# Adding stage of a mixture-of-experts kernel: narrow blocks spread from 64 rows instead of 96

**Trace summary.** How to read it: one execution, slowest core, us unless ns; L and a number is a source line. 1 busy time by engine, 2 the same in 40 slices (tenths; PEclk the granted TensorE clock), 3 DMA queues, 4 the chain that set the end, 5 groups by cost and what they waited for, 6 DMA issues and landing times.

```text
span 1460.5 us, 34988 instructions
## 1 busy us (share of the span) xinstructions
PE 1424.4 (98%) x13979; PEld 822.0 (56%) x13979; DVE 720.8 (49%) x1440; ACT 382.1 (26%) x670; POOL 217.9 (15%) x448
## 2 busy tenths in 40 slices
PE   9999999999999999999999999999999999999997
PEld 6998989977874345344443444434444344443444
DVE  6767999968646335233252332523325233342334
ACT  4634323345423022211112111121112211122114
POOL 1000000000014322121121211212112121122000
PEclk9999999999999999999999999999999999999998
DMA  3322333141238899999999999999999999999991
GB/s 141 107 71 104 116 116 115 64 177 76 102 129 324 328 419 417 417 424 422 421 424 423 424 423 423 425 423 425 422 425 423 422 424 422 426 421 424 426 409 62
DMA packets 45845, 459.54 MB, mean 315 GB/s; under 512 B 10177, under 2 KB 10690, under 8 KB 15458
## 3 DMA queue, kind: packets, MB, share of 16 engines
q1 hardware_dynamic: 37538, 450.74, 74.7%
q0 software_dynamic: 8256, 8.08, 1.6%
HBM read 456.37 MB, written 4.43 MB: 316 GB/s over the span
## 4 chain that ended last, share of the span: by engine, by line
PE 75%; DMA 19%; DVE 4%; ACT 1%; issue 1%; SPq 0%; DVEq 0%; ACTq 0%
PE bank L1936 40%; DMA ring<-in_moe 17%; PE bank L1617 16%; PE bank L1808 6%; PE bank L1997 4%; PE bank L1998 4%; DMA n_scratch<-reg_b 1%; DVE w_lo L1040 1%; PE bank L1745 1%; PE bank L1748 1%; PE bank L1760 0%; PE bank L1746 0%; PE bank L1775 0%; DVE reg_tq L1130 0%; DVE reg_tq L1056 0%
## 5 line engine op out<-in xcount | busy, mean ns | idle before, releaser
L1936 PE MATMUL bank<-ring,moe_f 128*32 128x256 f32 (+1 forms) x10296 | 835.4, 485 | 20.2 <-DMA ring<-in_moe 19.7
L1936 PEld LDWEIGHTS bank<-ring,moe_f 128*32 128x32 f32 x10296 | 331.3, 110 | 521.7 <-issue 379.2
L1516 DVE STREAM_TRANSPOSE moe_f<-bank 128x768 f32<-128x768 f32 (+1 forms) x32 | 27.5, 858 | 412.1 <-PE bank L1936 406.1
L946 ACT ACTIVATE moe_f<-moe_f 128x768 f32<-128x768 f32 (+1 forms) x32 | 23.8, 744 | 745.2 <-DVE moe_f L1522 745.2
L1617 PE MATMUL bank<-n_hi,w_hi 128*128 128x258 f32 (+2 forms) x608 | 190.6, 313 | 1.8 <-DVE w_lo L1040 1.8
L1617 PE MATMUL bank<-n_lo,w_hi 128*128 128x258 f32 (+2 forms) x608 | 186.4, 307 | 0.0
L1617 PE MATMUL bank<-n_hi,w_lo 128*128 128x258 f32 (+2 forms) x608 | 186.2, 306 | 0.0
L662 POOL DMA_INDIRECT moe_f<-n_scratch,idx_next x75 | 81.8, 1090 | 424.9 <-DVE moe_f L1497 407.8
L1553 DVE TENSOR_TENSOR reg_a<-reg_a,bank 128x512 f32<-128x512 f32 x120 | 82.5, 687 | 96.3 <-PE bank L1998 96.3
L955 ACT COPY moe_f<-bank 32x256 f32<-32x256 f32 x324 | 117.8, 364 | 22.4 <-PE bank L1936 18.7
L1617 PEld LDWEIGHTS bank<-n_hi,w_hi 128*128 128x128 f32 x608 | 114.4, 188 | 9.7 <-DVE w_lo L1040 2.3
(11 more groups left out here) (306 smaller groups left out, 1314.3 us busy)
## 6 DMA issues: line engine op xcount, KB each, us to landing
ring<-in_moe SPq DMA_DIRECT2D x184, 2048.0 KB, 15.1
ring<-in_w_in SPq DMA_DIRECT2D x24, 1024.0 KB, 5.0
ring<-in_moe SPq DMA_DIRECT2D x13, 1024.0 KB, 12.4
ring<-in_w_out SPq DMA_DIRECT2D x8, 1024.0 KB, 4.8
ring<-acs_scratch SPq DMA_DIRECT2D x4, 1024.0 KB, 6.8
reg_vcs<-in_xT SPq DMA_DIRECT2D x4, 528.0 KB, 5.6
reg_x<-in_xrow SPq DMA_DIRECT2D x4, 512.0 KB, 5.8
n_scratch<-reg_b SPq DMA_DIRECT2D x4, 512.0 KB, 3.8
```

The lines of the kernel that those rows point to most:

```text
L1936: ins = mm(out[l * LANE:(l + 1) * LANE, g * width:(g + 1) * width], x[:, at, g * LANE:(g + 1) * LANE], w[:, l * width:(l + 1) * width], st ...
```

**Old kernel.**

| | us |
|---|---|
| median of 3 runs | 1459.94 (1459.84 to 1462.18) |
| profiled execution, its own time | 1462.18 |
| span in that profile | 1460.5 |
| TensorE busy | 1424.4 (98%) |
| VectorE busy | 720.8 (49%) |
| ScalarE busy | 382.1 (26%) |
| GpSimd busy | 217.9 (15%) |

**Reference program.**

```python
    def run_block(args):
        tok, g, e = args
        xb = xt[tok]
        gu = xb @ w_gate_up[e] + b_gate_up[e]
        ...
        return (act @ w_down[e] + b_down[e]) * g[:, None]
    ...
    out = jnp.zeros((n_tok, d), n.dtype).at[slot_tok].add(yb.reshape(rows, d))
```

**Modification.** Three places are changed. VectorE writes `spread` for the rows of its own block (96 for a wide one, 64 for a narrow one), where it wrote 96 rows for every block. TensorE's two matmuls on home 1 read 64 rows (`all_n`), where they read 96, in every adding stage but the first, and in the last round. The number and order of instructions, their free sizes and their waits stay.

```diff
-                v.tensor_scalar(spread[n][all_w, :], tok_iota[all_w, :], cols[all_w, ds(j, 1)], None, ALU.is_equal
+                v.tensor_scalar(spread[n][rows, :], tok_iota[rows, :], cols[rows, ds(j, 1)], None, ALU.is_equal
                                 ).then_inc(spread_ready, 1)
...
                 spread_of(0, slice(0, P) if first else all_w, u, out, True, False)
-                spread_of(1, slice(0, P) if first else all_w, u, out, False, True).then_inc(acc_done, 1)
+                spread_of(1, slice(0, P) if first else all_n, u, out, False, True).then_inc(acc_done, 1)
...
                     spread_of(0, all_w, u, last_bank(u), True, False)
-                spread_of(1, all_w, u, last_bank(u), False, True).then_inc(part_done, 1)
+                spread_of(1, all_n, u, last_bank(u), False, True).then_inc(part_done, 1)
```

**Outcome.** Change in run time: +1.7%.

The changed kernel takes 1485.26 us (median of 4, 1484.33 to 1487.6) against 1460.34 us (median of 4, 1459.84 to 1462.18): slower by 1.7%, and clearly so (ratio 1.0171, 95% interval 1.0153 to 1.0188). The medians lie 24.9 us apart; the two profiled executions 1485.57 - 1462.18 = 23.4 us, their spans 1484.0 - 1460.5 = 23.5 us. The forecast was 1485.5 us, and a difference of 25.5 us.

What follows compares the result with a forecast made beforehand. Transfers were taken to bound the loop, TensorE only 1.28 us per pair behind. Fourteen stages at 3.0 us, 42.0 - 16.7 + 0.2 = 25.5 us, gave 1485.5 us against the median; range 1465 to 1506.

Steps and rivals of the forecast that it cites:

- VectorE's write at nothing: VectorE's selection matrix on 64 rows for 96, 15 times: taken as 0, hidden by TensorE's stream; uncovered 2.4 us at most.
- The rows themselves at nothing: TensorE's matmuls in 14 stages and the end: 64 rows for 96 don't shorten a matmul, taken as 0.
- A change of row kind at 0.20 us, 15 per stage: Between 96-row and 64-row matmuls inside an adding stage: 0.20 us each, so a stage grows by 3.0 us (2.1 to 5.3).
- the estimate of 0.16 us from the two pages: Price per change from the skill pages' load time and drain, giving a total 8 us lower; the trace's halves were preferred.
- What the waits give back, 16.7 us: TensorE's 13 waits for weights between changed stages, 1.28 us each, absorb 16.7 us of the stages' growth.
- The tail: Last round: one change ahead of the first sum ScalarE waits for, 0.2 us; two more changes hidden.
- Transfers: Weight transfers in the loop: the eighth lands 4.9 us early, so the wait goes and stays away; DMA share about 0.97.
- The clock, put at nothing: TensorE's granted clock is full in the loop; gaps of 0.2 us are put at nothing for it.
- that 64 rows are no kind of their own: Rival, inside a stage: no change cost, or only 0.09 us paid; 1460 to 1462 us; chance 0.08 (including below 0.1 us).
- the price of 0.35 us per change: Rival, inside a stage: no overlap of load and matmul, +57, 1517 us; chance 0.10 for 0.25 us and more.
- that the waits give nothing back: Rival, in the loop: longer stages issue transfers later and TensorE waits as before; +42.0 + 0.2, 1502 us; chance 0.05.
- that fewer rows are cheaper: Rival, stage matmuls: 64 rows at two thirds of 0.23 us, only the last round gaining 1.2 us; 1458 to 1460; chance 0.03.

Runs made afterwards that it cites:

- write_only: Kernel before with only VectorE's selection matrix cut to 64 rows for narrow blocks, matmuls still reading 96: 1460.41 us, ratio 1.0002.
- all64: Changed kernel with the wide block's matmuls on 64 rows too, in all stages but the first and in the last round: 1460.68 us, ratio 1.0009.
- k80: Kernel before with 80 rows for 96 in the narrow block's matmuls in the stages: 1460.46 us, ratio 1.0003.
- load_96: Kernel before with one matmul more in each unit of the 14 later stages, all of one row kind: 1468.02 us against 1460.25.
- alt31: Changed kernel with each unit's four matmuls alternating wide and narrow, 31 changes of row kind per stage for 15: 1640.5 us, ratio 1.1237.
- k32: Changed kernel with 32 rows for 64 in the narrow block's matmuls in the stages: 1568.58 us, ratio 1.0739.
- few4: Kernel before with 64 rows for the narrow block in units 0 and 1 of a stage alone, 4 changes per stage: 1461.04 us, ratio 1.0008.
- snake8: Changed kernel with every second unit turned round, 8 changes of row kind per stage for 15: 1465.9 us, ratio 1.0039.
- nolow: Kernel before without the narrow block's low-part matmul in each unit of the 14 later stages: 1460.6 us, ratio 0.9998.
- all32: Kernel before with 32 rows for both blocks' matmuls in the 14 later stages, no change of row kind inside a stage: 1500.78 us, ratio 1.0283.

**Why the prediction was right, step by step.**

**VectorE's write at nothing:** right, 472 for 477 ns, and no time of its own (write_only). **The rows themselves at nothing:** right for 64 (all64). The reason given for it doesn't reach further down: with 32 rows the clock falls, which the prediction, arguing from 16-row matmuls that were only eight in a row, didn't see.

**A change of row kind at 0.20 us, 15 per stage:** right, 0.207 measured, 3.1 us per stage for 3.0. Both halves stand in the changed kernel's timeline as forecast, 0.32 and 0.34 us. That 64 rows are another kind than 96 was a choice by argument, which no row of before showed. It is shown by all64 and k80 together: 64 beside 64 costs nothing, 80 beside 96 next to nothing, 64 beside 96 0.207 us. Where between 64 and 80 rows the line runs, no run tells. The rule of the Trainium skill (TensorEngine Tiling (Array Packing), Key Properties: changing the tiling mode drains TensorE) agrees with these distances; the estimate of 0.16 us from the two pages was too low.

**What the waits give back, 16.7 us:** right in kind, and the term that was mis-sized most. A pair stood still for 1.47 us and not 1.28, 13 x 1.47 = 19.1 us. A likely reason, which no run tests: the wait is counted from where the last matmul's record ends, while in a stream the next matmul starts before that (0.23 us after the last one, whose record is 0.39 us long). The stage's 3.1 us for 3.0 and this error pull in opposite directions, and the forecast is closer by luck than its terms are: 14 x 3.10 - 19.1 = 24.3 us, for 25.3 forecast. The two profiled executions, laid side by side, show where their 23.5 us came up. Of the kernel before, the chain after the first changed stage and after the last:

```profile
628.21 33.72 PE bank L1936 x416
...
1417.48 14.82 PE bank L1936 x208
```

and of the changed kernel:

```profile
630.41 9.59 PE bank L1936 x111
...
1440.66 9.57 PE bank L1936 x109
```

The 13 pairs between them grew from 789.27 to 810.25 us, by 21.0 us, 1.61 each (the stand of 1.47 us is worked out from these same pairs, so this isn't a second proof of it; load_96 is). Ahead of them the first changed stage brought 630.41 - 628.21 = 2.2 us and not 3.1, as TensorE was released for it 0.9 us sooner in that execution (at 617.03 us for 617.93, after a wait of 0.3 us for 1.0). The tail brought (1484.0 - 1440.66) - (1460.5 - 1417.48) = 43.34 - 43.02 = 0.3 us for 0.2.

**Transfers:** right, the wait stays away. The bytes per second, 412 / 424 = 0.97, are as forecast; the share column fell only from 1.01 to 0.99. The engines idle where the prediction had them idle, just ahead of a pair's first issue, which came at 1195.19 us in this pair of the changed kernel:

```profile
1192.00:1194.00 2.00, 2.00 (x24) 0.64 (x20) 0.08 (x1) 0.00 (x0) 0.00 (x0) 1.00 0.99 410
1194.00:1196.00 2.00, 2.00 (x36) 0.92 (x30) 0.00 (x0) 0.00 (x0) 0.00 (x0) 1.00 0.62 262
1196.00:1198.00 2.00, 2.00 (x37) 1.04 (x32) 0.00 (x0) 0.00 (x0) 0.00 (x0) 1.00 1.07 246
```

What is missing in the last two of these lines, ((412 - 262) + (412 - 246)) x 2 / 412 = 1.5 us of transfers, is about the 1.7 us forecast (an estimate, taking 412 GB/s as full).

**The clock, put at nothing:** right for this change, but the weakest step, as no row was given for it and it held partly by luck. With twice the changes (alt31), or half the rows (k32), each of the changed stages loses the clock. How near to that the changed kernel itself is, no run tells.

**The rivals:** that 64 rows are no kind of their own is out by the changed kernel's timeline, with all64 and k80; the price of 0.35 us per change by the timeline as well; that the waits give nothing back by few4 and snake8; that fewer rows are cheaper by the distance of 0.23 us in all64.

**What to carry to other kernels.**

Before cutting the rows of a matmul, look at the rows of its neighbours: here a smaller contraction saved nothing, and going to 64 or 32 rows between matmuls of 96 cost 0.2 us each way. Group matmuls of one kind, or pad, as the kernel before does. In a loop whose transfers and matmuls are both near full, read how long TensorE really stands still per round, for it is what any new work there gets for free (1.47 us here: 4 changes per stage were free, 8 cost 6 us, 15 cost 25 us). For the same reason an unchanged total doesn't show that an edit is free: look at the stage. And read the granted clock of an experiment before its time.

**What the runs showed of the hardware that was not expected.**

The granted clock of TensorE fell from 2.4 to 1.2 GHz while the engine was listed as busy without a gap. It did so in stages of 32-row matmuls 0.23 us apart (5.4 us after the stage's start, 1500.8 us in all), in stages of 96 and 32 rows with 15 changes (1568.6 us) and in stages of 96 and 64 rows with 31 changes (1640.5 us). It did not in stages of 64 rows without a change, nor with 15 changes between 96 and 64. At half clock the distance of plain matmuls is 0.43 us for 0.23, and that of alternating ones 0.72 for 0.43. A listed busy share is therefore no promise of the full clock.

It also fell ahead of stages, during or just after waits for weights: in nolow with each wait of 2.6 to 3.9 us, and once in all64 after a wait of 1.96 us (0.58 from 677 to 680 us). A wait of 2.47 us in the kernel before left it full, so the length of the wait alone doesn't settle it. TensorE: Matmul & The Clock Gate (Part 1) of the Trainium skill says that the gate follows how busy the array has lately been. The falls after waits agree with that. Of the falls at a full busy column the runs show what brings them on, few rows (all32 against all64) or many changes (alt31 against the changed kernel), and not why.
